# Two of three norms without their root: the first feed-forward and the gate take unscaled operands, and the root multiplies their products

## The chip, the cores and the metric

The kernel runs on one core of one Trainium2 chip. The metric is the device time of one execution in microseconds (us), median of the runs. Of the core's engines, TensorE (PE) multiplies matrices, VectorE (DVE) and ScalarE (ACT) work elementwise, GpSimd (POOL) works elementwise out of SBUF, and SyncE (SP) issues the loads of weights.

## The reference, cut to what matters

Two transformer blocks follow each other on 256 tokens of 1024 features. Only the end of the first block is touched:

```python
def rmsnorm(x, gain):
    return x * rsqrt(mean(x * x, axis=-1) + 1e-6) * gain

x = x + mix                                   # glu branch of the S5 mixer
a = relu(rmsnorm(x, norm_ffn) @ mlp_w1)       # 1024 -> 4096
x = x + (a * a) @ mlp_w2                      # 4096 -> 1024
gate = sigmoid(rmsnorm(x, norm_ple) @ ple_gate_w)
x = x + (p @ ple_w) * gate                    # then the second block, over x and ctx
```

The root is one number for each token, so it commutes with the matrix product over features, and with a relu, as it is positive.

## The kernel before

Activations are kept transposed: `x[:, k, t]` is feature tile k (8 of 128 features) and token t. Every fp32 product is made of three products of fp32r parts, hi by hi, lo by hi and hi by lo (`products` in `gemm_pe`, L2490 to L2492). `xh` and `xl` are the parts of the activations, `wh` and `wl` those of the weights.

**Weights.** They stream in tiles of 1 MB (8 k-tiles by 256 columns) through a ring `raw` of four slots. SP loads them in the order of the list `RINGSEQ` (`load`, L606 and L614), each as soon as the slot's tenant of four places before has been used. ACT copies half a tile to `wh` (`split_hi`, L799, 128x1024), POOL subtracts for `wl` (L2478), PE multiplies two half blocks of 24 products. Among the weights `RINGSEQ` has 48 blocks of the modulation matrix `w_ada` ("ada"). PE uses these straight from `raw` (`ada_block`, L649) in places fixed by hand. After the phases glu, mlp2 and ple stand three of them, the tail; a fourth block of the tail, which comes behind the next phase's first two weight tiles in the ring, is passed to `norm_pe` as `late`.

**Phases.** `glu` (8 tiles: gate and value in turn), `mlp1` (16), `mlp2` (16, four for one unit of output), `ple` (8: the gate's tile of 8 k-tiles and a small tile `ple_w` of 2 k-tiles in turn). On ACT, `gemm_act` walks through the tiles: first half of the split of the tile two ahead, then the tile's eviction (`evac`), then the second half of that split. An extra step for a tile (`before`) comes ahead of it. Two PSUM units of `gb` take turns, and PE waits until a unit was drained (`wait_drained`). `lead` lets the first half blocks of a phase take each k-tile as it becomes ready (`leading`).

**The norms.** Norm 0 is ahead of mlp1, norm 1 ahead of ple, norm 2 ahead of the second block. While the residuals are added, DVE squares features 0 to 5 (`squares`, L1073, L1079), and ACT squares the last two (`squares_act`, L875). Then, on PE, `norm_sums_pe` sums over features with eight products of one column (L946, L951), five unused products follow (L926), and `norm_spread_pe` spreads the root over all partitions into `mb[:, 0]` (L966). Between them DVE works the inverse root out in a chain of small operations (`rms_head_dve`, L1018 to L1002, the last writes `diag`). After the spread, `norm_dve` multiplies each of eight tiles of x by gain and root into the ring `sqr` (L1112), ACT makes `xh` (`operand_act`, L1094), DVE makes `xl` (L1123).

**Evictions.** In mlp1 ACT applies Relu out of PSUM to `th` (L2342) and so drains the unit, DVE squares to `pr` (L3028), ACT copies to `hidh` (L2345), DVE subtracts for `hidl` (L3030). In ple ACT applies Tanh out of PSUM (`pair_tanh`, L847); DVE multiplies with the tile of `ple_w` (L3006), adds to x (L3011), and squares.

**Beside the phase ple.** `context_transposes` runs on PE after its tiles 1, 3 and 7: after tile 1 `ada_select` (L663), which needs ACT's copy `ada_copy` (L657), and context transposes (L2746); after tile 3 more of these, once ACT copied the first ones to x (L2361); after tile 7 sums of context squares (L892), which need squares by ACT (L2366) and by POOL (L2460 to L2465). ACT does its part of that in `context_copy`, ahead of tiles 1, 3, 5 and 7.

Of the kernel before, what the change touches and what calls it, by code (L numbers as in the profile page):

```python
# [106 lines left out]
def build(nc, A, out, spill):  # L107
    ctx = ExitStack()
    with ctx:
# [119 lines left out]
        wsq = sqr[:, 2, SEQ:2 * SEQ]  # L229
        arena2 = part_m.mark[0]  # L230
# [150 lines left out]
        s_r = sem("relu_ready")  # L381
# [175 lines left out]
        HOME = {0: 40, 1: 40, 7: 40, "layer": 40}  # L557
# [544 lines left out]
        def norm_dve(dve, T1, n, gain, ring, dg, shift=None):  # L1102

            _, T, _ = NORMS[n]
            if n == 2:
                first_rms_dve(dve, T1)
            else:
                rms_dve(dve, T1, n, dg, D, EPS)
            for k in range(KD + 1):
                if k < KD:  # L1110
                    for i, part in enumerate(parts(T)):
                        ins = nc.vector.scalar_tensor_tensor(ring[:, k % 4, part], x[:, k, part], gain(k, i),  # L1112
                                                             mb[:, 0, part], ALU.mult, ALU.mult)
                        if i < len(parts(T)) - 1:
                            T1.add(ins)
                    ins.then_inc(s_xn, 1)
                if k:
                    dve.wait_ge(s_xh, op0[n] + k)
                    for i, part in enumerate(parts(T)):
                        here = home(n, T) if T == SEQ else part  # L1120
                        src, hi, lo = ring[:, (k - 1) % 4, part], xh[:, k - 1, here].bitcast(F32), xl[:, k - 1, here]
                        if shift is None:
                            ins = nc.vector.tensor_tensor(lo, src, hi, ALU.subtract)  # L1123
                        else:
                            ins = nc.vector.scalar_tensor_tensor(lo, src, shift(k - 1, i), hi,  # L1125
                                                                 ALU.add, ALU.subtract)
                        if i < len(parts(T)) - 1:
                            T1.add(ins)
                    ins.then_inc(s_xl, 1)

# [1086 lines left out]
        def _(act):  # L2217
# [117 lines left out]
            gemm_act(act, p_glu, pair_tanh(act, p_glu, SEQ), tail=lambda: squares_act(act, 0, sqr), split_first=False)  # L2335
            act.dma_start(pnat[:, :, :], A["p"][0, 0].rearrange("(a p) d -> p a d", p=P)).then_inc(s_p, 16)
            operand_act(act, 0, sqr)
# [10 lines left out]
            gemm_act(act, p_m2, lambda it, j: None, tail=lambda: squares_act(act, 1, sqr), split_first=False)  # L2348
# [4 lines left out]
            operand_act(act, 1, sqr)  # L2353
# [14 lines left out]
            gemm_act(act, p_pl, pair_tanh(act, p_pl, SEQ), context_copy,  # L2368
# [118 lines left out]
        def gemm_pe(pe, p, T, X, need=None, after=None, lead=()):  # L2487
# [23 lines left out]
            def turn(it):  # L2511
                for j in range(p.body):
# [8 lines left out]
                    for b in range(2):  # L2521
# [10 lines left out]
                        ins.then_inc(mm_done, 1)  # L2532
                    i = it * p.body + j
# [11 lines left out]
        def _(pe):  # L2545
# [159 lines left out]
            norm_pe(pe, 0, sqr, diag, lambda: ada_block(pe, ada_tail["glu"][3]))  # L2705
            gemm_pe(pe, p_m1, SEQ, X2(0, SEQ), operand(1), lead=THREE)
# [52 lines left out]
        def _(dve):  # L2759
# [236 lines left out]
            def gated_residual(p, T, more=None):  # L2996
# [3 lines left out]
                def turn(it):  # L3000
                    for j in range(0, p.body, 2):
                        s = (j // 2) % 2
                        wait_drained(dve, p, it, j, 1)
# [9 lines left out]
                        squares(D1, sqr, f, 2, slice(0, T), more=more)  # L3013
                for it in range(trips):
# [3 lines left out]

            modulation_part(dve, D1, 0)
            gated_residual(p_glu, SEQ)  # L3020
            norm_dve(dve, D1, 0, vec(V_NFFN), sqr, diag)
# [14 lines left out]
            step(v.tensor_tensor(msc[:, 0, 0, :, 0], msc[:, 0, 0, :, 0], vecs[:, V_NFIN:V_NFIN + 8], ALU.mult))  # L3036
            for u in range(4):
# [5 lines left out]
                squares(D1, sqr, 2 * u, 2, slice(0, SEQ))  # L3043
            for j in (0, 4):
                wait_drained(dve, p_m2, 1, j, 1)
            dve.sem_inc(s_res, 1)
            norm_dve(dve, D1, 1, vec(V_NPLE), sqr, diag)
            dve.wait_ge(s_ph, 1)
            v.tensor_tensor(ptl[:, :, :], gb[:, 3, :].rearrange("p (k t) -> p k t", k=2), pth[:, :, :].bitcast(F32),
                            ALU.subtract).then_inc(s_pl, 1)  # L3050
            D1.add(v.memset(gsq[:, :, 0], 1.0))
# [47 lines left out]
```

## Time and profile before

| | |
|---|---|
| median of 3 runs | 2043.73 us (2043.5 to 2045.62) |
| the profiled execution: time, span | 2041.48 us, 2039.7 us |
| PE busy | 95% of the span |
| DVE, ACT, POOL busy | 46%, 37%, 55% |
| granted TensorE clock, mean | 0.965 |

Times of the rows are microseconds from the start of the span. Glu's products run from 139.3 to 186.1, mlp1 from 198.3, mlp2 to 410.7, ple from 423.5 to 457.7. A granted clock of 1.00 is 2.4 GHz, 0.50 is 1.2 GHz. The end of a product is modelled, and a few records are missing.

### The profile page before, as it was taken

Reading aid. Unit: us, or ns where it says so; the run is one execution under the profiler, and the core shown is the slowest. Engines: PE = TensorE matmul, PEld = TensorE weight load, DVE = VectorE, ACT = ScalarE, POOL = GpSimd, SP = SyncE. Lnnn points to the kernel's source line nnn. Section 1 sums busy time; section 2 is a strip of 40 time slices with the busy share of each in tenths; the row PEclk is TensorE's granted clock in tenths of the full one; section 3 lists DMA queues with packets and bytes.
Section 4 is the critical chain, followed back from the end, with each engine's and each line's share of the span. In section 5 each row is a group of like instructions: output and inputs, shape, how many; then the busy total and the mean of one; then the engine's idle time right before and its main releaser. Section 6 shows DMA issues by size and latency. Waiting matters only on the chain.

```text
span 2039.7 us, 33055 instructions
## 1 busy us (share of the span) xinstructions
PE 1927.6 (95%) x13867; PEld 1697.2 (83%) x13867; DVE 932.9 (46%) x1677; ACT 750.5 (37%) x1209; POOL 1113.1 (55%) x611
## 2 busy tenths in 40 slices
PE   6879999989999999999999999999999998989997
PEld 4558899987988689878777888888898997989997
DVE  7955441164555693662344111113557756363112
ACT  4333443233233722452323222222335526434443
POOL 6536777764344544344352444444368754777885
PEclk7779999999999999899998999999999999999999
DMA  7376788876213032212421323322255331555653
GB/s 162 117 259 218 262 285 270 278 247 218 80 46 107 14 114 73 63 32 93 144 93 62 104 78 109 103 80 85 90 159 156 110 109 32 179 167 165 183 179 101
DMA packets 299706, 276.72 MB, mean 136 GB/s; under 512 B 19771, under 2 KB 296773, under 8 KB 299301
## 3 DMA queue, kind: packets, MB, share of 16 engines
q1 hardware_dynamic: 297044, 271.43, 42.3%
q10 hardware_dynamic: 2192, 2.77, 0.4%
q8 instruction: 110, 1.80, 0.4%
q0 software_dynamic: 320, 0.40, 0.1%
q14 instruction: 40, 0.32, 0.0%
HBM read 266.70 MB, written 4.19 MB: 133 GB/s over the span
## 4 chain that ended last, share of the span: by engine, by line
PE 83%; DVE 8%; ACT 3%; POOL 2%; issue 2%; DMA 2%; SPq 1%; DVEq 0%; ACTq 0%; POOLq 0%
PE gb L2490 18%; PE gb L2492 17%; PE gb L2491 17%; PE gb L1443 4%; PE gb L1445 4%; PE gb L1444 4%; PE gb L1667 3%; PE gb L1669 3%; PE gb L1668 3%; PE mb L649 2%; POOL wl L2478 2%; PE mb L1175 1%; ACT wh L799 1%; PE mb L1242 1%; DMA raw<-in_w_ada 1%
## 5 line engine op out<-in xcount | busy, mean ns | idle before, releaser
L2478 POOL TENSOR_TENSOR wl<-raw,wh 128x1024 fp32r<-128x1024 f32 (+3 forms) x452 | 980.9, 2188 | 836.5 <-ACT wh L799 836.3
L799 ACT CAST wh<-raw 128x1024 fp32r<-128x1024 f32 (+3 forms) x452 | 418.9, 938 | 738.4 <-PE gb L2492 357.1
L2490 PE MATMUL gb<-xh,wh 128*128 128x256 f32 (+1 forms) x1856 | 604.3, 326 | 16.5 <-DVE xl L1125 6.7
L2491 PE MATMUL gb<-xl,wh 128*128 128x256 f32 (+1 forms) x1856 | 599.9, 323 | 0.0
L2492 PE MATMUL gb<-xh,wl 128*128 128x256 f32 (+1 forms) x1856 | 599.6, 323 | 0.0
L2490 PEld LDWEIGHTS gb<-xh,wh 128*128 128x128 f32 x1856 | 352.3, 190 | 55.5 <-issue 14.9
L2492 PEld LDWEIGHTS gb<-xh,wl 128*128 128x128 f32 x1856 | 352.2, 190 | 27.7
L2491 PEld LDWEIGHTS gb<-xl,wh 128*128 128x128 f32 x1856 | 352.4, 190 | 27.2
L1443 PE MATMUL gb<-wh,xh 128*128 128x256 f32 x608 | 174.7, 287 | 1.4 <-POOL wl L2478 1.3
L1444 PE MATMUL gb<-wh,xl 128*128 128x256 f32 x608 | 172.9, 284 | 0.0
L1445 PE MATMUL gb<-wl,xh 128*128 128x256 f32 x608 | 172.8, 284 | 0.0
L1443 PEld LDWEIGHTS gb<-wh,xh 128*128 128x128 f32 x608 | 117.5, 193 | 3.3 <-issue 3.2
L1667 PE MATMUL gb<-fhh,wh 128*128 128x512 f32 (+1 forms) x352 | 118.2, 336 | 0.0
L1444 PEld LDWEIGHTS gb<-wh,xl 128*128 128x128 f32 x608 | 117.5, 193 | 0.3 <-issue 0.2
L1669 PE MATMUL gb<-fhh,wl 128*128 128x512 f32 (+1 forms) x352 | 117.8, 335 | 0.0
L1668 PE MATMUL gb<-fhl,wh 128*128 128x512 f32 (+1 forms) x352 | 117.7, 334 | 0.0
L1445 PEld LDWEIGHTS gb<-wl,xh 128*128 128x128 f32 x608 | 117.4, 193 | 0.0
L2166 DVE SCALAR_TENSOR_TENSOR x<-gb,mod,x 128x256 f32<-128x256 f32 x72 | 31.9, 480 | 167.5 <-PE gb L1669 136.5
L2490 PE MATMUL gb<-brh,wh 128*128 128x512 f32 (+1 forms) x256 | 87.3, 341 | 7.9 <-POOL wl L2478 4.3
L2491 PE MATMUL gb<-brl,wh 128*128 128x512 f32 (+1 forms) x256 | 87.0, 340 | 0.0
L2492 PE MATMUL gb<-brh,wl 128*128 128x512 f32 (+1 forms) x256 | 86.9, 340 | 0.0
L2188 DVE SCALAR_TENSOR_TENSOR pr<-th,gb 128x1024 f32<-128x1024 f32 (+1 forms) x22 | 21.0, 955 | 136.0 <-ACT th L1801 136.0
(460 smaller groups left out, 2924.0 us busy)
## 6 DMA issues: line engine op xcount, KB each, us to landing
raw<-in_w_in SPq DMA_DIRECT2D x62, 1024.0 KB, 5.3
raw<-in_w_ada SPq DMA_DIRECT2D x48, 1024.0 KB, 6.7
raw<-in_w_ffn SPq DMA_DIRECT2D x44, 1024.0 KB, 5.1
raw<-in_mlp_w SPq DMA_DIRECT2D x32, 1024.0 KB, 5.2
raw<-in_w_ffn SPq DMA_DIRECT2D x16, 768.0 KB, 4.6
raw<-in_w_ffn SPq DMA_DIRECT2D x16, 640.0 KB, 4.2
raw<-in_ssm_w_glu SPq DMA_DIRECT2D x8, 1024.0 KB, 6.3
raw<-in_w_out SPq DMA_DIRECT2D x8, 1024.0 KB, 5.1
```

The source lines that it names most:

```text
L649: ins = nc.tensor.matmul(o[c:c + 32, :], sc[:, k, 30 - 2 * b:62 - 2 * b], W[:, k, :], start=(b == 0 and k < 4), stop=(n == n1 - 1 and k >= 4))
L799: nc.scalar.copy(split_half(wh, p, j, h), raw_half(p, it, j, h)).then_inc(hi_ready, 1)
L1443: nc.tensor.matmul(g[:, t, :], xh[:, k, ts], H[:, k], start=(k == 0), stop=False)
L1444: nc.tensor.matmul(g[:, t, :], xl[:, k, ts], H[:, k], start=False, stop=False)
L1445: ins = nc.tensor.matmul(g[:, t, :], xh[:, k, ts], L[:, k], start=False, stop=(k == KD - 1))
L1667: nc.tensor.matmul(o, H[:, kk, :], XH, start=(k == 0), stop=False)
L1668: nc.tensor.matmul(o, H[:, kk, :], XL, start=False, stop=False)
L1669: ins = nc.tensor.matmul(o, L[:, kk, :], XH, start=False, stop=(k == kt - 1))
L2478: nc.gpsimd.tensor_tensor(split_half(wl, p, j, h), raw_half(p, it, j, h), split_half(wh, p, j, h).bitcast(F32), ALU.subtract)\
L2490: nc.tensor.matmul(o, H[:, k, :], XH, start=st, stop=False)
L2491: nc.tensor.matmul(o, H[:, k, :], XL, start=False, stop=False)
L2492: return nc.tensor.matmul(o, L[:, k, :], XH, start=False, stop=sp_)
```

## The change

- **Operands ahead of the root.** While glu's residuals (and mlp2's) are added, DVE multiplies each new tile of x by its gain alone (`operand_early_dve`), ACT makes `xh` (`operand_early_act`), DVE makes `xl` (`operand_early_lo_dve`). The columns of `xh` and `xl` for norm 0 move from 40 to 256, clear of those that glu still reads.
- **Sums and spread inside the next phase.** `norm_pe` with its five unused products goes. The tail's fourth ada block stands at once behind the other three; at mlp2's end only the four small transposes of p stand ahead of it. The eight sums stand ahead of k-tile 6 of the next phase's first tile, the spread behind the first half block of mlp1's second tile, or behind ple's second tile.
- **The root at the eviction.** DVE copies the spread root to SBUF (`rb`). In mlp1 DVE evicts (max with 0, times root) and ACT squares. In ple DVE evicts (times root) and ACT applies Tanh in place.
- mlp1 leads with two half blocks instead of three; ACT splits mlp1's and ple's first tile ahead of the last squares (`split_first`).

On PE, between glu and mlp1 (`raw,sc` is an ada block, `ones,sqr` a sum, `const,diag` the spread, `xh,wh` mlp1's first product). Before:

```order
L946 MATMUL mb<-ones,sqr 128x1 [waits squares_of_six_tiles_summed]
L946 MATMUL mb<-ones,sqr 128x1 x3
L951 MATMUL mb<-ones,sqr 128x1 [waits square_ready]
L951 MATMUL mb<-ones,sqr 128x1 x3
L926 MATMUL gb<-ones 128x256 x5
L966 MATMUL mb<-const,diag 128x128 [waits diagonal_ready]
L966 MATMUL mb<-const,diag 128x128
L649 MATMUL mb<-raw,sc 32x256 [waits landed1]
L649 MATMUL mb<-raw,sc 32x256 x7
L2490 MATMUL gb<-xh,wh 128x256 [waits weights_lo_ready,operand_lo,unit_drained1,unit_drained0]
```

On PE at the same place, of the change:

```order
L652 MATMUL mb<-raw,sc 32x256 [waits landed2]
L652 MATMUL mb<-raw,sc 32x256 x7
L652 MATMUL mb<-raw,sc 32x256 [waits landed1]
L652 MATMUL mb<-raw,sc 32x256 x7
L2531 MATMUL gb<-xh,wh 128x256 [waits operand_lo,weights_lo_ready,unit_drained0]
```

The ada block that waits for landed1 stands ahead of mlp1's first product in both; the sums, the unused products and the spread are gone from here. On PE, inside mlp1's first tile, of the change:

```order
L2532 MATMUL gb<-xl,wh 128x256
L2533 MATMUL gb<-xh,wl 128x256
L949 MATMUL mb<-ones,sqr 128x1 [waits squares_of_six_tiles_summed]
L949 MATMUL mb<-ones,sqr 128x1 x3
L954 MATMUL mb<-ones,sqr 128x1 [waits square_ready]
L954 MATMUL mb<-ones,sqr 128x1 x3
L2531 MATMUL gb<-xh,wh 128x256 [waits operand_lo]
```

The eight sums now stand between products of the phase. On ACT, in ple from the first tile's eviction on (`wh<-raw` is a split, `th` the gate, `adat` the copy for `ada_select`). Before:

```order
L799 CAST wh<-raw 128x1024 [waits half_block_multiplied,landed2]
L847 ACTIVATE th<-gb 128x512 [waits half_block_multiplied]
L799 CAST wh<-raw 128x1024 [waits half_block_multiplied,landed2]
L657 COPY adat<-mb 128x256 [waits ada_group_selected,ada_block_used]
L799 CAST wh<-raw 128x256 [waits half_block_multiplied,landed3] x2
```

On ACT at the same place, of the change:

```order
L802 CAST wh<-raw 128x1024 [waits half_block_multiplied,landed2]
L2408 ACTIVATE th<-th 128x512 [waits unit_drained0]
L802 CAST wh<-raw 128x1024 [waits half_block_multiplied,landed2]
L660 COPY adat<-mb 128x256 [waits ada_group_selected,ada_block_used]
L802 CAST wh<-raw 128x256 [waits half_block_multiplied,landed3] x2
```

The Tanh, which waited for products, now waits for DVE's eviction; the second half split and the copy for `ada_select` are still queued behind it.

The diff, cut to its core:

```diff
-        HOME = {0: 40, 1: 40, 7: 40, "layer": 40}
+        HOME = {0: SEQ, 1: 40, 7: 40, "layer": 40}
...
+        def operand_early_dve(dve, n, gain, k):
+
+            nc.vector.tensor_scalar(scaled[:, k % 4, :], x[:, k, 0:SEQ], gain(k, 0), None, ALU.mult).then_inc(s_xn, 1)
...
+        def root_to_sbuf_dve(dve, T1, n, dg):
+
+            rms_head_dve(dve, T1, n, dg, D, EPS)
+            dve.wait_ge(s_rb, n + 1)
+            T1.add(nc.vector.tensor_copy(rb, mb[:, 0, 0:SEQ]))
+            T1.wait()
...
             def relu(it, j):
-                multiplied(act, p_m1, it, j)
-                nc.scalar.activation(two(th, j % 2, SEQ), gview(p_m1, j, SEQ), ACT.Relu)\
-                    .then_inc(drained[unit(p_m1, j)[0]], 1)
+                wait_drained(act, p_m1, it, j, 1)
+                nc.scalar.activation(two(pr, j % 2, SEQ), two(th, j % 2, SEQ), ACT.Square).then_inc(s_r, 1)
...
-            operand_act(act, 1, sqr)
...
+            def scaled_tanh(it, j):
+                if j % 2 == 0:
+                    wait_drained(act, p_pl, it, j, 1)
+                    t = two(th, (j // 2) % 2, SEQ)
+                    nc.scalar.activation(t, t, ACT.Tanh, scale=0.5).then_inc(s_gt, 1)
...
-            norm_pe(pe, 0, sqr, diag, lambda: ada_block(pe, ada_tail["glu"][3]))
-            gemm_pe(pe, p_m1, SEQ, X2(0, SEQ), operand(1), lead=THREE)
+            ada_block(pe, ada_tail["glu"][3])
+
+            def first_mlp(it, j, k):
+                if it == 0 and j == 0:
+                    if k == 6:
+                        norm_sums_pe(pe, 0, sqr)
+                    pe.wait_ge(s_xl, 8 + k + 1)
+
+            def first_spread(it, j):
+                if it == 0 and j == 1:
+                    norm_spread_pe(pe, 0, diag)
+            gemm_pe(pe, p_m1, SEQ, X2(0, SEQ), first_mlp, lead=THREE[0:2], mid=first_spread)
...
-            norm_pe(pe, 1, sqr, diag, lambda: ada_block(pe, ada_tail["mlp2"][3]))
+            ada_block(pe, ada_tail["mlp2"][3])
...
                     if j == 0:
+                        if k == 6:
+                            norm_sums_pe(pe, 1, sqr)
                         pe.wait_ge(s_xl, 16 + k + 1)
...
                 if i == 1:
+                    norm_spread_pe(pe, 1, diag)
                     ada_select(pe, 2)
...
-                        wait_drained(dve, p, it, j, 1)
+                        if following is None:
+                            multiplied(dve, p, it, j)
+                            v.tensor_tensor(two(th, s, T), gview(p, j, T),
+                                            rb.unsqueeze(1).to_broadcast([P, 2, T]), ALU.mult)\
+                                .then_inc(drained[unit(p, j)[0]], 1)
+                            dve.wait_ge(s_gt, 2 * it + j // 2 + 1)
...
-                    wait_drained(dve, p_m1, it, j, 1)
-                    v.tensor_tensor(two(pr, s, SEQ), two(th, s, SEQ), two(th, s, SEQ), ALU.mult).then_inc(s_r, 1)
+                    multiplied(dve, p_m1, it, j)
+                    v.scalar_tensor_tensor(two(th, s, SEQ), gview(p_m1, j, SEQ), 0.0,
+                                           rb.unsqueeze(1).to_broadcast([P, 2, SEQ]), ALU.max, ALU.mult)\
+                        .then_inc(drained[unit(p_m1, j)[0]], 1)
```

## Rows read from the trace of the kernel before

**Rows 1.** Chain that ended last, glu to mlp1: start, length, what was followed
```profile
186.11 1.91 PE mb L649 x32
188.04 8.31 DMA raw<-in_w_ada
196.39 1.93 PE mb L649 x16
198.33 0.51 PE gb L2490
```

**Rows 2.** Timeline of PE between glu and mlp1: start, length, instruction, idle before it
```profile
188.77 1.05 PE L946 MATMUL mb<-ones,sqr 128*128 128x1 f32 x8
...
190.58 2.40 PE L926 MATMUL gb<-ones 128*128 128x256 f32 x10
194.08 0.71 PE L966 MATMUL mb<-const,diag 128*128 128x128 f32 x4 [1.10 <-DVEq L1023]
```

**Rows 3.** Chain that ended last, mlp2 to ple
```profile
413.53 8.00 DMA raw<-in_w_ada
421.58 1.94 PE mb L649 x16
```

**Rows 4.** Stretches: length, busy of PE, PEld, DVE, ACT, POOL, clock, DMA, GB/s
```profile
196.00:198.00 2.00, 1.61 (x16) 0.59 (x16) 1.97 (x3) 0.42 (x2) 2.00 (x2) 0.58 1.09 386
198.00:200.00 2.00, 2.00 (x13) 1.75 (x9) 2.00 (x2) 0.29 (x1) 1.69 (x1) 0.56 1.08 384
```

**Rows 5.** Timeline of DVE, root of norm 0: first of 15 operations and last, then a product
```profile
190.75 0.16 DVE L1018 TENSOR_SCALAR rs<-mb 128x2 f32<-128x2 f32 x1 [3.12 <-PE mb L951]
...
193.55 0.42 DVE L1002 SCALAR_TENSOR_TENSOR diag<-gb,rs 128x256 f32<-128x256 f32 x1
194.83 0.87 DVE L1112 SCALAR_TENSOR_TENSOR sqr<-x,vecs,mb 128x256 f32<-128x256 f32 x2 [0.86 <-PE mb L966]
```

**Rows 6.** Chain that ended last, mlp1's first eviction
```profile
206.86 0.13 PE gb L2492
...
208.65 2.51 DVE pr L3028
...
212.83 2.39 POOL wl L2478
```

**Rows 7.** Timeline of PE: the first products after two waits for weights
```profile
215.27 0.38 PE L2490 MATMUL gb<-xh,wh 128*128 128x256 f32 x1 [0.74 <-POOL wl L2478]
309.10 0.39 PE L2490 MATMUL gb<-hidh,wh 128*128 128x256 f32 x1 [0.64 <-POOL wl L2478]
```

**Rows 8.** Timeline of ACT in ple
```profile
429.84 1.05 ACT L799 CAST wh<-raw 128x1024 fp32r<-128x1024 f32 x1 [1.94 <-PE gb L2492]
430.80 0.59 ACT L847 ACTIVATE th<-gb 128x512 f32<-128x512 f32 x1
432.22 0.38 ACT L657 COPY adat<-mb 128x256 f32<-128x256 f32 x1
456.38 0.60 ACT L847 ACTIVATE th<-gb 128x512 f32<-128x512 f32 x1 [4.14 <-PE gb L2492]
457.40 0.62 ACT L2366 ACTIVATE cxsq<-x 128x512 f32<-128x512 f32 x1
```

**Rows 9.** Timeline of PE in ple: the first instruction after each of three waits
```profile
432.65 0.30 PE L663 MATMUL mb<-const,adat 128*128 128x32 f32 x1 [1.12 <-ACT adat L657]
442.35 0.33 PE L2746 MATMUL mb<-const,cxnat 128*128 128x128 f32 x1 [1.13 <-ACT x L2361]
459.69 0.24 PE L892 MATMUL mb<-ones,cxsq 128*128 128x1 f32 x1 [1.94 <-POOLq L2465]
```

**Rows 10.** Timeline of DVE: a pair in glu; ple's third pair, first and last operation
```profile
174.70 0.69 DVE L3006 SCALAR_TENSOR_TENSOR pr<-th,gb 128x512 f32<-128x512 f32 x1 [4.47 <-PE gb L2492]
...
450.68 0.69 DVE L3006 SCALAR_TENSOR_TENSOR pr<-th,gb 128x512 f32<-128x512 f32 x1 [3.04 <-PE gb L2492]
...
457.00 1.41 DVE L1079 TENSOR_TENSOR sqr<-sqr 128x512 f32<-128x512 f32 x1
```

More of the change, by code:

```diff
@@ L229, in build @@
         wsq = sqr[:, 2, SEQ:2 * SEQ]
+        scaled = sqr[:, :, SEQ:2 * SEQ]
+        rb = sqr[:, 3, SEQ:2 * SEQ]
         arena2 = part_m.mark[0]
@@ L380, in build @@
         s_pn = sem("p_transposed")
-        s_r = sem("relu_ready")
+        s_r = sem("scaled_relu_squared")
+        s_gt = sem("scaled_gate_tanh")
         s_rq = sem("relu_squared")
@@ L1129, in norm_dve, with operand_early_lo_dve, operand_early_act @@
                     ins.then_inc(s_xl, 1)
+        def operand_early_dve(dve, n, gain, k):
+            nc.vector.tensor_scalar(scaled[:, k % 4, :], x[:, k, 0:SEQ], gain(k, 0), None, ALU.mult).then_inc(s_xn, 1)
+        def operand_early_lo_dve(dve, n, k):
+            dve.wait_ge(s_xh, op0[n] + k + 1)
+            nc.vector.tensor_tensor(xl[:, k, home(n, SEQ)], scaled[:, k % 4, :], xh[:, k, home(n, SEQ)].bitcast(F32),
+                                    ALU.subtract).then_inc(s_xl, 1)
+        def operand_early_act(act, n, k0, k1):
+            for k in range(k0, k1):
+                act.wait_ge(s_xn, op0[n] - KD + k + 1)
+                nc.scalar.copy(xh[:, k, home(n, SEQ)], scaled[:, k % 4, :]).then_inc(s_xh, 1)
+        def root_to_sbuf_dve(dve, T1, n, dg):
[3 more added lines that the diff above has]
+            T1.wait()
         def vec(col):
@@ L2334, in _, with glu_operand, glu_tail @@
             ada_copy(act, 0)
-            gemm_act(act, p_glu, pair_tanh(act, p_glu, SEQ), tail=lambda: squares_act(act, 0, sqr), split_first=False)
+            def glu_operand(it, j):
+                if j % 2 and it + j > 1:
+                    operand_early_act(act, 0, 4 * it + j - 3, 4 * it + j - 1)
+            def glu_tail():
+                operand_early_act(act, 0, 6, 8)
+                squares_act(act, 0, sqr)
+            gemm_act(act, p_glu, pair_tanh(act, p_glu, SEQ), glu_operand, tail=glu_tail)
             act.dma_start(pnat[:, :, :], A["p"][0, 0].rearrange("(a p) d -> p a d", p=P)).then_inc(s_p, 16)
-            operand_act(act, 0, sqr)
             def relu(it, j):
-                multiplied(act, p_m1, it, j)
-                nc.scalar.activation(two(th, j % 2, SEQ), gview(p_m1, j, SEQ), ACT.Relu)\
-                    .then_inc(drained[unit(p_m1, j)[0]], 1)
+                wait_drained(act, p_m1, it, j, 1)
+                nc.scalar.activation(two(pr, j % 2, SEQ), two(th, j % 2, SEQ), ACT.Square).then_inc(s_r, 1)
                 act.wait_ge(s_r, 4 * it + (j + 1))
@@ L2347, in _, with mlp_operand, mlp_tail @@
             ada_copy(act, 1)
-            gemm_act(act, p_m2, lambda it, j: None, tail=lambda: squares_act(act, 1, sqr), split_first=False)
+            def mlp_operand(it, j):
+                u = 2 * it + j // 4
+                if u and j % 4 == 2:
+                    operand_early_act(act, 1, 2 * u - 2, 2 * u)
+            def mlp_tail():
+                operand_early_act(act, 1, 6, 8)
+                squares_act(act, 1, sqr)
+            gemm_act(act, p_m2, lambda it, j: None, mlp_operand, tail=mlp_tail)
             act.wait_ge(s_pn, 1)
@@ L2485, in build, with gemm_pe @@
         THREE = ((0, 0), (0, 1), (1, 0))
-        def gemm_pe(pe, p, T, X, need=None, after=None, lead=()):
+        def gemm_pe(pe, p, T, X, need=None, after=None, lead=(), mid=None):
             def products(o, H, L, k, XH, XL, st, sp_):
@@ L2532, in turn @@
                         ins.then_inc(mm_done, 1)
+                        if mid is not None and b == 0:
+                            mid(it, j)
                     i = it * p.body + j
@@ L2994, in _, with gated_residual @@
                     gelu_lo(d - 1)
-            def gated_residual(p, T, more=None):
+            def gated_residual(p, T, more=None, following=None):
                 trips = p.n // p.body
@@ L3013, in turn @@
                         squares(D1, sqr, f, 2, slice(0, T), more=more)
+                        if following is not None:
+                            following(f)
                 for it in range(trips):
@@ L3017, in gated_residual, with operand_behind, tiles @@
                 dve.sem_inc(s_res, 1)
+            def operand_behind(n, gain):
+                def tiles(f):
+                    for k in range(f, f + 2):
+                        operand_early_dve(dve, n, gain, k)
+                    for k in range(f - 2 if f else 0, f if f < 6 else KD):
+                        operand_early_lo_dve(dve, n, k)
+                return tiles
             modulation_part(dve, D1, 0)
-            gated_residual(p_glu, SEQ)
-            norm_dve(dve, D1, 0, vec(V_NFFN), sqr, diag)
+            gated_residual(p_glu, SEQ, following=operand_behind(0, vec(V_NFFN)))
+            root_to_sbuf_dve(dve, D1, 0, diag)
             def hid_turn(it):
@@ L3043, in _ @@
                 squares(D1, sqr, 2 * u, 2, slice(0, SEQ))
+                last_operand(2 * u)
             for j in (0, 4):
```

7 lines of the change are left out of this document (5 added, 2 removed).

## The prediction

> **What bounds the kernel now.** The table of busy shares says first that PE works 95% of the span, so that only its waits, its low clock and work added to it can move the time. I then followed the chain that ended last through the end of the first block. At mlp1's start it does not run over the norm. It goes from the tail's ada blocks to a load of `w_ada` that ends at 196.39, over the fourth ada block (1.93 us) to mlp1's first product at 198.33 [rows 1]. At ple's start it is the same: the load ends at 421.58, and an ada block of 1.94 us follows [rows 3]. The timeline of PE shows what stands under that wait: the sums from 188.77, the unused products from 190.58, the spread at 194.08, ended by 194.79 [rows 2], 1.6 us before the load. The reader is to see that the norm ends early here, by a small margin, and that the load ends last. Each load is issued when the ring's slot is free, which the tail's own blocks on PE decide (188.04 and 413.53, where the chain turns to the load), not the norm.
>
> After the starts, PE waits at five places: twice for weights [rows 7], and in ple for the copy `adat`, for the context's copy and for POOL's squares of the context [rows 9].
>
> **The two starts.** The change takes sums, spread, root and unused products out of this stretch, and DVE's first operands with them. All that stood beside the load. The fourth ada block stays ahead of the first product and waits for the same load, so both starts stay: 0 us won. The operands are made during glu and mlp2 now. DVE there waits 4.47 us between pairs [rows 10], ACT is busy for 37% of the span, and the last operands have until 198.33. I cost them at nothing; if that cover were gone, a late split would show as a wait for `wl` such as [rows 7], 0.7 us each.
>
> The idle time ahead of the fourth block grows from 1.6 us to the whole of about 7.5 us. Its restart already runs at a low clock: 0.58 and 0.56 in the four microseconds from 196 [rows 4], which costs 4 times 0.43, 1.7 us. So the unused products did not keep the clock up, and I put 0 us here, with one more such stretch (1.7 us) at each start as the upper end. The Trainium skill, "TensorE: Matmul & The Clock Gate", section on HAM oscillation, says that a long enough wait for a DMA brings the clock down, so that what follows begins cold. By that rule taken alone the removal of the filling products would add 1.7 us at each start, 3.4 us in all; by the rows it adds nothing, since the start is cold before.
>
> **mlp1.** Sums and spread now take PE's time between products: 190.58 less 188.77 is 1.8 us for the eight sums, 0.7 us for the spread [rows 2]: +2.5 us that the load hid before. Against that, PE's wait of 0.74 us for `wl` [rows 7] should go. It came from ACT's queue: the second half split of the third tile stands behind an eviction in which DVE took 2.51 us [rows 6]. Now the root decides that eviction. The first sum begins after 36 products of the first tile, about 203.3. From the first sum to DVE's start are 1.98 us (188.77 to 190.75), the root takes 3.22 us (190.75 to 193.97) [rows 2, 5], so it is ready at 208.5, while PE reaches the spread at about 209.4. The spread takes 0.75 us to reach DVE, the copy of the root some 0.45 (half of 0.87, [rows 5]), the product 0.69 [rows 10], ACT's Square and copy 0.6 each, the split 1.05 [rows 8], POOL's half 2.4 [rows 6]: 215.9. PE needs it at 209.4 plus spread, two half blocks of 2.9 and an ada block of 1.0, 216.9. One microsecond is left, so the wait goes: -0.74. The same for the wait of 0.64 us at mlp2's start, where DVE's square of the same kind stood in ACT's way: -0.64. Elsewhere in mlp1 PE had no wait, so a shorter eviction gives nothing. Together +2.5 - 0.74 - 0.64 = **+1.1 us**.
>
> **ple.** Here the change puts a wait in front of a queue. ACT's order there is: half split, Tanh, half split, copy `adat`. The Tanh began at 430.80 and PE got `adat` at 432.65, 1.85 us later [rows 8, 9]. Now the Tanh waits for DVE's product with the root. The leading products ended by 429.84 [rows 8], the sums begin 12 products (1.4 us) earlier, 428.4. Root ready: 428.4 + 1.98 + 3.22 = 433.6. Spread to DVE 0.75, copy 0.45, product 0.69: 435.5. Plus 1.85: 437.4. PE, which had its sums and spread meanwhile (2.5 us, covered by this), resumes at 437.4 instead of 432.65: +4.8 us, some 3 of them idle. Next come the other waits of [rows 9]. The context's copy stands behind the next Tanh, and that now has DVE's 0.69 us and a handoff ahead: +0.74. The third chain, POOL's squares, starts from the split behind the Tanh after that: +0.74 again, so POOL alone would be done at 459.69 + 6.3 = 466.0. ACT's squares of the context stand behind the fourth Tanh (456.38 to the end of the squares at 458.02, 1.64 us, [rows 8]), and that now waits for DVE's product, queued behind the third pair's work, 450.68 to 458.41, 7.7 us [rows 10]. Moved by 5.5 us this pair ends at 463.9; with 0.69 and 1.64 it is 466.3. So PE's sums of the context come at 466.3 instead of 459.69: **+6.6 us** from the start of ple on. Behind it the sums of the context and three ada blocks take PE several microseconds, in which the last residual is added; the next norm moves as a whole.
>
> **Clock inside ple.** The wait of some 3 us before `adat` has no counterpart in the trace of before. Its lower end is 0 (the shorter waits of [rows 9] are shorter than it), nothing is won. The upper end is one low stretch as in [rows 4], 1.7 us. I take the upper end, since in [rows 2] waits of 1.1 and 1.6 us with a spread between them were enough for a low clock.
>
> **The sum.** +1.1 + 6.6 = +7.7, with the clock +9.4 us. Against the profiled execution, 2041.48 us, that is 2050.9. It lies 2.25 us below the median of the runs, 2043.73; the forecast for the median is **2053.1 us**, slower by 0.46%. What this kernel's measurement can tell from no change is about 0.2%, 4.1 us.
>
> **The rivals.**
> 1. *Nothing is lost in ple's later waits.* The wait of 1.13 us and that of 1.94 us [rows 9] end at points that may be set by something that does not move. Then they take up 3.1 us of the 4.8, and the two steps of 0.74 and the clock's 1.7 fall away: +1.1 + 1.7 = +2.8, 2046.5, within 0.2%. For it: 3 us of idle PE lie there. Against it: both chains go back to products of the same phase through ACT's queue, as in [rows 8], so they move with it.
> 2. *The loads come earlier, and not slower.* If the load of the fourth ada block ended earlier than at 196.39 and 421.58, the early operands would let the products start at once. I grant operands at about 191 in mlp1 (estimated from glu's end at 186.1 and the few operations of the last pair), and 3 us at ple's start. Then -7.5 - 3 + 7.7 = -2.8, about 2041. It decides from some 4 us of earlier landing at each start. Against it: the load waits for the slot that the tail's second block frees, and PE's order up to there is unchanged; the chain gives it 8 us in both places [rows 1, 3].
> 3. *The clock falls more often.* One low stretch more at each start: +9.4 + 3.4 = +12.8, 2056.5. For it: PE now idles without a break before each start. Against it: the starts are cold before the change.
>
> **Numbers.** Forecast 0.62, rival 1 0.18, rival 2 0.07, rival 3 0.13. Rivals 2 and, in part, 1 are left out of the range: from 2046.5, which takes in rival 1's time, to 2057, rival 3's. The forecast's own spread, with or without the low stretch, is 2051.4 to 2053.1. Slower by over 0.2% is above 2047.8: forecast, rival 3 and a small part of rival 1, 0.80. Same: most of rival 1 and about half of rival 2, 0.16. Faster: 0.04, if the loads come earlier and ple's waits stay away.
>
> **What would show it.** Right: PE's last wait before mlp1 and ple still ends with a load of `w_ada`, about 10 us behind glu's and mlp2's ends; eight sums inside the first tiles, with no wait of 0.74 after them; a wait of about 3 us before the product with `adat`, ended by ACT; longer waits than 1.13 and 1.94 after it. Wrong: a start of mlp1 less than 8 us behind glu's last product, or `adat` in time at the end of ple's first small tile. A new wait for `wl` in glu or mlp2 would say that the early operands are not free.

## The result, and the profile after

The changed kernel takes **2056.54 us** (median of 5 runs, 2049.44 to 2058.22) against 2043.73 for the kernel before in the same comparison: a ratio of 1.0053, 95% interval 1.0034 to 1.0071, so 7 to 14.5 us slower. Its profiled execution has a span of 2052.0 us and a mean granted clock of 0.959; before 2039.7 and 0.965. The 12.3 us between the spans are what the stages below add up to. One execution of all the runs, the profiled one of run 9 at 4753.98 us, took over twice the time of the others and is left out of that run's ratio and of every reading of a trace.

The timeline of PE in the changed kernel at the two starts (start, length, engine, line, what, [idle time ahead of it and what ended it]). L652 is the ada block, L949 and L954 the sums, L969 the spread:

```profile
182.84 2.80 PE L652 MATMUL mb<-raw,sc 128*32 128x256 f32 x48
192.33 1.08 PE L652 MATMUL mb<-raw,sc 128*32 128x256 f32 x8 [6.70 <-DMA raw<-in_w_ada]
...
200.48 0.95 PE L949 MATMUL mb<-ones,sqr 128*128 128x1 f32 x8
201.29 1.03 PE L954 MATMUL mb<-ones,sqr 128*128 128x1 f32 x8
206.58 0.61 PE L969 MATMUL mb<-const,diag 128*128 128x128 f32 x4
...
413.15 0.66 PE L2771 MATMUL gb<-const,x 128*128 128x128 f32 x4
418.97 1.93 PE L652 MATMUL mb<-raw,sc 128*32 128x256 f32 x16 [5.16 <-DMA raw<-in_w_ada]
421.51 0.55 PE L2531 MATMUL gb<-xh,wh 128*128 128x256 f32 x1 [0.60 <-issue]
```

Read against [rows 1 to 3]: the fourth ada block still waits for the load of `w_ada` at both starts. At mlp1's start nothing ends later than that load. At ple's start the block ends at 420.90, and the first product follows 0.60 us later. It needs both halves of its tile's `wl` (`leading`), and POOL's second half ends at 421.41:

```profile
418.87 2.54 POOL L2519 TENSOR_TENSOR wl<-raw,wh 128x1024 fp32r<-128x1024 f32 x1
```

In the kernel before that half ended at 422.87, 0.57 us ahead of the first product. In runs 4, 5 and 10 the first product also starts 0.1 us behind it.

The sums, which stood beside the load, now stand at 200.48 between products. The waits of 0.74 and 0.64 us for `wl` [rows 7] have no counterpart after.

The same timeline in ple, which answers to [rows 9]:

```profile
428.36 0.95 PE L949 MATMUL mb<-ones,sqr 128*128 128x1 f32 x8
429.17 1.03 PE L954 MATMUL mb<-ones,sqr 128*128 128x1 f32 x8
...
433.57 0.71 PE L969 MATMUL mb<-const,diag 128*128 128x128 f32 x4 [0.43 <-DVEq L1026]
437.62 1.06 PE L666 MATMUL mb<-const,adat 128*128 128x32 f32 x4 [3.34 <-ACT adat L660]
...
451.13 1.09 PE L2802 MATMUL mb<-const,cxnat 128*128 128x128 f32 x8 [1.89 <-ACT x L2397]
...
463.17 0.39 PE L2531 MATMUL gb<-xh,wh 128*128 128x256 f32 x1 [0.97 <-POOL wl L2519]
469.32 0.58 PE L895 MATMUL mb<-ones,cxsq 128*128 128x1 f32 x4 [1.66 <-ACT cxsq L2402]
```

Who made `adat` late: DVE copies the root, then evicts the first gate pair.

```profile
434.32 0.42 DVE L1154 COPY sqr<-mb 128x256 f32<-128x256 f32 x1 [0.86 <-PE mb L969]
...
435.01 0.69 DVE L3061 TENSOR_TENSOR th<-gb,sqr 128x512 f32<-128x512 f32 x1
```

ACT waits for that with the Tanh, and has a half split and the copy of `adat` queued behind it.

```profile
435.74 0.63 ACT L2408 ACTIVATE th<-th 128x512 f32<-128x512 f32 x1 [3.21 <-DVE th L3061]
436.27 1.03 ACT L802 CAST wh<-raw 128x1024 fp32r<-128x1024 f32 x1
437.21 0.36 ACT L660 COPY adat<-mb 128x256 f32<-128x256 f32 x1
```

The windows of 2 us behind that wait (window, its length, busy time and count of PE, PEld, DVE, ACT, POOL, granted clock, DMA share, GB/s) show the clock:

```profile
436.00:438.00 2.00, 0.38 (x2) 0.38 (x2) 1.53 (x3) 2.00 (x5) 0.62 (x1) 0.85 0.00 0
438.00:440.00 2.00, 2.00 (x11) 2.00 (x11) 2.00 (x1) 0.18 (x1) 2.00 (x2) 0.50 0.00 0
440.00:442.00 2.00, 2.00 (x12) 2.00 (x11) 1.93 (x3) 0.00 (x0) 1.90 (x3) 0.50 0.27 86
442.00:444.00 2.00, 2.00 (x11) 2.00 (x11) 0.18 (x1) 0.00 (x0) 0.00 (x0) 0.50 1.05 372
444.00:446.00 2.00, 2.00 (x18) 2.00 (x17) 0.00 (x0) 0.89 (x1) 0.00 (x0) 0.95 0.60 206
```

PE is busy in full from 438 to 444, at 0.50, with 11 or 12 products in 2 us where the full clock has 19 to 21. And the first 14 us from each start's fourth ada block on, in the changed kernel:

```profile
192.33:206.33 14.00, 14.00 (x102) 12.73 (x103) 2.74 (x15) 1.05 (x1) 4.36 (x3) 0.78 0.82 290
418.97:432.97 14.00, 13.39 (x92) 12.05 (x92) 5.61 (x17) 1.74 (x3) 4.37 (x4) 0.71 0.68 245
```

The same windows of the kernel before:

```profile
196.39:210.39 14.00, 14.00 (x112) 12.63 (x112) 9.38 (x15) 3.99 (x8) 5.49 (x3) 0.88 0.79 270
421.58:435.58 14.00, 12.88 (x102) 11.42 (x103) 11.08 (x21) 6.45 (x14) 7.64 (x5) 0.88 0.61 218
```

Fourteen microseconds at 0.78 and 0.71 instead of 0.88 are 1.4 and 2.4 us of lost work.

**Where the 12.3 us are**, stage by stage on PE's timeline, before to after:

| stage | before | after | difference |
|---|---|---|---|
| up to glu's end (the same products on PE) | 186.04 | 182.84 | -3.2 |
| glu's end to the end of mlp1's third tile | 32.27 | 34.09 | +1.8 |
| rest of mlp1 | 86.03 | 86.69 | +0.7 |
| mlp2 | 106.34 | 105.51 | -0.8 |
| mlp2's end to ple's first product | 12.76 | 12.38 | -0.4 |
| ple's first product to the product with `adat` | 9.21 | 16.11 | +6.9 |
| on to the second transposes of the context | 9.70 | 13.51 | +3.8 |
| on to the sums of the context | 17.34 | 18.19 | +0.9 |
| on to the second block's first product | 17.98 | 20.15 | +2.2 |
| the rest of the program | 1562.0 | 1562.5 | +0.5 |

The first line is not shown to be the change's. It arises before glu's product with `adat`, and kernels with the same code up to there reach glu's end at 182.85 (run 3) to 189.90 (run 8).

### The profile page after: what moved, and what is told of

It is laid out like the page before. It is cut to its first block, busy times and chain, and to the rows that moved or that the text cites. A ratio compares the mean times of both kernels' runs of the same rounds, so it can differ in the third digit from the quotient of the medians.

```text
span 2052.0 us, 33023 instructions
## 1 busy us (share of the span) xinstructions
PE 1928.0 (94%) x13847; PEld 1700.7 (83%) x13847; DVE 935.3 (46%) x1683; ACT 751.8 (37%) x1209; POOL 1113.0 (54%) x611
## 4 chain that ended last, share of the span: by engine, by line
PE 84%; DVE 9%; ACT 2%; DMA 2%; issue 2%; POOL 1%; SPq 1%; DVEq 0%; ACTq 0%
PE gb L2531 18%; PE gb L2532 18%; PE gb L2533 18%; PE gb L1469 4%; PE gb L1471 4%; PE gb L1470 4%; PE gb L1694 3%; PE gb L1695 3%; PE gb L1693 3%; PE mb L652 2%; PE mb L1201 1%; PE mb L1268 1%; DMA raw<-in_w_ada 1%; ACT wh L802 1%; PE gb L1190 1%
## 5 line engine op out<-in xcount | busy, mean ns | idle before, releaser
L2531 PEld LDWEIGHTS gb<-xh,wh 128*128 128x128 f32 x1856 | 355.7, 192 | 54.2 <-issue 14.6
```

The source lines that it names most:

```text
L2531: nc.tensor.matmul(o, H[:, k, :], XH, start=st, stop=False)
```

## The experiments

All ratios are to the kernel before, measured beside it; 0.001 is 2.04 us. The theories: **Q**, the loss is ACT's queue behind a Tanh that waits for the root; **P**, it is the place of sums and spread; **C**, it is the clock behind longer idling at the starts; **H**, the columns of `xh` and `xl` set the products' pitch. The rival to Q and P: the new evictions themselves cost.

**1. Norm 0 alone as changed** (operands, sums and eviction of mlp1; the norm ahead of ple as before). The edit is the parts of the diff that name norm 0, `HOME`, `relu` and `hid_turn`.

> Only the norm ahead of mlp1 is as changed; the norm ahead of ple is as before. By the stage sums of the two profiles (start of mlp1 +1.8, rest of mlp1 +0.7, start of mlp2 -0.8) this half costs about 1.7 us, so 2045.5 us by the comparison with the kernel before (2044.5 to 2047). By the prediction's own terms (+2.5 for sums and spread, -0.74 and -0.64 for the waits, +1.7 for one low-clock stretch if it falls here) 1.1 to 2.8 us. A rival, that the early operands of the first norm hamper glu itself (VectorE and ScalarE then have more to do in each pair of tiles), would show as a longer stretch from glu's first product to its last, by over 1 us, and as 2048 us or more.

Measured: ratio 0.9997 (0.9985 to 1.0009). This half costs nothing that can be measured, 1.8 us at most by the interval. Glu isn't hampered: from the product with `adat` in glu to glu's end it is 40.8 us in this kernel as in the kernel before.

**2. Norm 1 alone as changed** (the rest of the diff).

> Only the norm ahead of ple is as changed; the norm ahead of mlp1 and mlp1's eviction are as before. If the loss lies in ple's first tiles, as the stage sums of the two profiles say (-1.0 at the start, +7.5, +3.8, +0.9, +2.2), this kernel is at about 2054 to 2057 us, and the two halves add up to the whole change. If the two halves interact (the clock's state carried from mlp1's start to ple's), it is below 2050 us. The profile should again show PE waiting over 3 us for ScalarE's copy of adat in ple's second tile.

Measured: 1.0051 (1.0033 to 1.0069), the whole loss. From ple's first product to the second block's first it takes 64.1 us (before 54.2, changed kernel 68.0), with a wait of 3.34 us for `adat`, 1.87 for the context's copy, 0.98 and 1.65 behind it. The halves add up.

**3. The operands' columns alone.**

```diff
-        HOME = {0: 40, 1: 40, 7: 40, "layer": 40}
+        HOME = {0: SEQ, 1: 40, 7: 40, "layer": 40}
```

> The kernel before with one number changed: the operands of mlp1 lie from column 256 of xh and xl in place of column 40. If the place of the operand sets the pitch of the products (theory H), the 48 products of a single tile of mlp1 take 5.94 us in place of 5.86 and mlp1 as a whole about 0.7 us more: 2044.4 us, and the stage sums of the first norm's half are explained without the evictions. If the place is nothing to PE, pitch and time stay (2043.7 us), and the slower tiles of mlp1 come from the new eviction.

Measured: 0.9993 (0.9978 to 1.0008), too coarse for 0.7 us. The trace tells it: two ada blocks of mlp1 with a single tile between them, of this kernel,

```profile
215.25 1.07 PE L649 MATMUL mb<-raw,sc 128*32 128x256 f32 x16
222.19 1.07 PE L649 MATMUL mb<-raw,sc 128*32 128x256 f32 x16
```

and of the kernel before:

```profile
218.31 1.07 PE L649 MATMUL mb<-raw,sc 128*32 128x256 f32 x16
225.20 1.07 PE L649 MATMUL mb<-raw,sc 128*32 128x256 f32 x16
```

6.94 us against 6.89 for the same 48 products and block (6.83 in other places of the kernel before), and 11.70 against 11.46 to 11.59 for the products of a double tile. The rest of mlp1 takes 86.68 us here, 86.69 in the changed kernel and 86.03 before, and 85.64 in run 7, which has the column 40 with the eviction. So H holds: the +0.7 in the rest of mlp1 is the column, not the eviction.

**4. `adat` copied ahead of the first Tanh.** The first context transposes move one tile on, since the wait for `adat` had also kept them behind DVE's reading of the spread root in the same PSUM bank.

```diff
-                if 4 * it + j == 1:
+                if 4 * it + j == 0:
                     ada_copy(act, 2)
...
-                if i not in (1, 3):
+                if i not in (2, 3):
                     return
-                c = (i - 1) // 2
+                c = i - 2
                 if c == 0:
                     pe.wait_ge(s_cx, 16)
+                    pe.wait_ge(s_gt, 1)
```

> The changed kernel with the copy of adat ahead of the first Tanh in ScalarE's queue, and the first four context transposes one tile later (after the root is in SBUF), since nothing else would order them behind its reading. If ScalarE's queue behind the Tanh is what ple loses (theory Q), the wait of 3.34 us for adat goes, and with it the low clock that follows it (about 3.3 us): 2 to 6.6 us less than the changed kernel, so 2050 to 2054.5 us. If the transposes then wait, or VectorE's late gate products hold the banks, the same time is lost one tile later, and the kernel stays at 2056 us, with a wait at the third or fourth tile in place of the one at the second.

Measured: 1.0025 (1.0009 to 1.0042), about half of the loss gone; its interval and the changed kernel's just overlap. PE in ple, of this kernel:

```profile
431.17 0.71 PE L969 MATMUL mb<-const,diag 128*128 128x128 f32 x4 [0.41 <-DVEq L1026]
431.72 0.53 PE L666 MATMUL mb<-const,adat 128*128 128x32 f32 x4
433.36 0.39 PE L2531 MATMUL gb<-xh,wh 128*128 128x256 f32 x1 [1.11 <-DVE th L3062]
...
444.10 1.09 PE L2803 MATMUL mb<-const,cxnat 128*128 128x128 f32 x8 [0.99 <-ACT x L2397]
```

The wait of 3.34 us is gone. The next late thing is DVE's eviction, which frees the bank: 1.11 us. The ten microseconds from 430 have a mean clock of 0.83 here; the six from 438 in the changed kernel are at 0.50. From ple's first product to the second block's 60.3 us, 7.7 less than in the changed kernel. Q holds, for about half of the loss.

**5. Filling products where PE idles** ahead of both fourth ada blocks.

```diff
+            all_drained(pe, p_glu)
+            unused_products(12)
             ada_block(pe, ada_tail["glu"][3])
...
+            unused_products(10)
             ada_block(pe, ada_tail["mlp2"][3])
```

> The changed kernel with products that nobody reads put where PE now idles before each fourth ada block: 12 of them behind glu, 10 behind the p transposes, at 0.48 us each 5.8 and 4.8 us of the 8.0 and 5.2 us that it idles there. They change nothing else. If the low clock at the two starts comes from that idling (theory C), the first tiles of mlp1 and of ple run at full clock: 6.1 and 8.2 us of work at the low clock become half of that, 3 and 4 us less, so about 2049.5 us by the comparison with 2056.5 (2048 to 2053 for a part of it). If the clock falls there for another reason, or the loss is ScalarE's queue alone, it stays within 1 us of the changed kernel.

Measured: 1.0033 (1.0017 to 1.0048), 4.1 us less than the changed kernel's ratio, though the intervals overlap. PE had idled 6.70 us ahead of the first block, not 8.0. The starts of this kernel, PE's timeline (an unused product leaves two records):

```profile
187.33 5.45 PE L929 MATMUL gb<-ones 128*128 128x256 f32 x24
195.04 1.93 PE L652 MATMUL mb<-raw,sc 128*32 128x256 f32 x16 [2.26 <-DMA raw<-in_w_ada]
...
415.16 4.48 PE L929 MATMUL gb<-ones 128*128 128x256 f32 x20
421.53 1.07 PE L652 MATMUL mb<-raw,sc 128*32 128x256 f32 x16 [1.89 <-DMA raw<-in_w_ada]
```

The first 14 us from each block on have a mean clock of 0.88 and 0.88, as before the change. From glu's end to the second block's first product this trace has 304.8 us, the changed kernel's 306.6: 1.9 of the 4.1 us. C gets support, but not at both starts alike: see the fourth point below. The wait for `adat` is 3.33 us here too, so C and Q cost apart from each other.

**6. Sums, root and spread ahead of the fourth ada block again**, for both norms; unscaled operands and the new evictions stay.

```diff
-            ada_block(pe, ada_tail["glu"][3])
+            norm_pe(pe, 0, sqr, diag, lambda: ada_block(pe, ada_tail["glu"][3]))
...
-            ada_block(pe, ada_tail["mlp2"][3])
+            norm_pe(pe, 1, sqr, diag, lambda: ada_block(pe, ada_tail["mlp2"][3]))
```

(and the calls of sums and spread inside the two phases go; `norm_pe` brings its five unused products back; ACT splits the two first tiles behind the last squares again; DVE takes the root ahead of `ptl`).

> The changed kernel with the sums of squares, the root and its spread ahead of the fourth ada block again (in the time in which its load is awaited), for both norms; operands without the root, and the root multiplied into the products, stay. If the place of the sums is the loss (theories P and Q: 2.1 us of sums and spread per norm on PE's path, and the root late for the first Tanh and so for adat), almost all of it goes: within 1.5 us of the kernel before. If the multiplication at the eviction is the loss (one more VectorE operation of 0.69 us per gate pair, and ScalarE's Tanh behind it), it stays over 5 us slower than before.

Measured: 1.0008 (0.9996 to 1.002), 1.6 us more than before. Nearly all of the loss is gone, and the rival, that the evictions are the loss, falls. But the edit takes away P, Q and C at once: PE idles only 1.84 and 0.77 us ahead of the fourth blocks again, and the first 14 us from them have a clock of 0.89 and 0.88. So it doesn't tell the three apart; runs 4, 5 and 9 do that. Ple still takes 58.0 us instead of 54.2.

**7. The eviction of mlp1 alone**, in the kernel before: DVE takes max(0) out of PSUM, ACT squares.

```diff
-                    v.tensor_tensor(two(pr, s, SEQ), two(th, s, SEQ), two(th, s, SEQ), ALU.mult).then_inc(s_r, 1)
+                    v.tensor_scalar(two(th, s, SEQ), gview(p_m1, j, SEQ), 0.0, None, ALU.max)\
+                        .then_inc(drained[unit(p_m1, j)[0]], 1)
...
-                nc.scalar.activation(two(th, j % 2, SEQ), gview(p_m1, j, SEQ), ACT.Relu)\
-                    .then_inc(drained[unit(p_m1, j)[0]], 1)
+                nc.scalar.activation(two(pr, j % 2, SEQ), two(th, j % 2, SEQ), ACT.Square).then_inc(s_r, 1)
```

> The kernel before with mlp1's eviction alone as in the change: VectorE takes max(0) out of PSUM, ScalarE squares. If the waits for wl at mlp1's fourth tile and at mlp2's start (0.74 and 0.64 us before, both gone in the changed kernel) go because of the eviction, they go here too and the kernel is 1.4 us faster than before (2042.3 us, a ratio of 0.9993, at the edge of what the rounds can tell; the trace decides). If they went because glu's operands are early, they stay.

Measured: **0.998 (0.9967 to 0.9992), 2044.68 us beside 2048.03**: faster than both kernels. PE's timeline has no wait between these two ada blocks of this kernel, where [rows 7] had 0.74:

```profile
211.00 1.07 PE L649 MATMUL mb<-raw,sc 128*32 128x256 f32 x16
217.83 1.07 PE L649 MATMUL mb<-raw,sc 128*32 128x256 f32 x16
```

The 0.64 at mlp2's start is gone too. So both waits went by the eviction; in run 2, with the old one, the first is there again with 0.73. The groups of DVE in mlp1 (line, engine, operation, names, shape, count, then busy time and mean ns) show why, of the kernel before

```profile
L3028 DVE TENSOR_TENSOR pr<-th 128x512 f32<-128x512 f32 x14 | 27.1, 1933 | 37.5 <-ACT th L2342 37.5
```

and of this one:

```profile
L3027 DVE TENSOR_SCALAR th<-gb 128x512 f32<-128x512 f32 x15 | 10.4, 690 | 32.1 <-PE gb L2491 32.0
```

The operation between ACT's two steps takes 0.69 us instead of 1.93. More than the 1.4 us of the waits isn't accounted for by the trace: from glu's end to ple's first product it is 237.2 us, 0.2 less than before, with a lower clock at mlp1's start (0.79 over 14 us).

**8. That eviction, and more unused products** behind the sums of norms 0 and 1 (7 instead of 5) and behind the spread (3).

```diff
-            unused_products(5)
+            unused_products(5 if late is None else 7)
             norm_spread_pe(pe, n, dg)
+            if late is not None:
+                unused_products(3)
```

> The kernel before with that eviction, and with 7 unused products in place of 5 behind the sums of the two norms and 3 more behind the spread, where PE waits for the root (1.1 us) and the load (0.7 to 1.6 us). If the one low-clock stretch at each start comes from those two waits together, it goes at both: 3.4 us less than before besides the 1.4 us of the eviction, 2039 us by the comparison with 2043.7. If the clock falls by what lies before them, nothing changes, and if the extra products run past the load's landing the kernel loses up to 1 us at each start.

Measured: 0.9992 (0.998 to 1.0003). Both starts run at a clock of 1.00 in its profile, and glu's end to ple's first product takes 235.6 us, 1.6 less than in run 7. But ple and the norm behind it take 1.1 us more, and the time is no better than with the eviction alone. Inside mlp1's first tile PE waits 0.17 and 1.12 us for DVE's `xl` there, which it did not in the kernel before. A clock won at the starts didn't show in the total.

**9. Both remedies of the changed kernel at once** (the edits of runs 4 and 5).

> Both remedies of the changed kernel at once: adat's copy ahead of the first Tanh (alone a ratio of 1.0025 to the kernel before), and products that nobody reads where PE idles before the fourth ada blocks (alone 1.0033; the changed kernel 1.0053). If ScalarE's queue (Q) and the low clock at the two starts (C) are separate losses, the gains of 5.7 and 4.1 us add up and the kernel is at a ratio of about 1.0005 (1.000 to 1.0015), 2045 us by the comparison with 2043.7. If both remedies work by the same thing, the clock in ple's first tiles, it stays at 1.002 to 1.0025.

Measured: 1.0009 (0.9994 to 1.0025): the two gains add up, and Q and C account for nearly all of the loss. Sums and spread still stand between products here, so P's price and the gain by mlp1's eviction (run 7) together leave 1.8 us, 5.1 at most by the interval.

**10. The gate's half with sums, root and spread early** (run 2 with the second edit of run 6).

> The kernel before with the operands of ple early and without the root, and the root multiplied into the gate's products, but with sums, root and spread where they were, ahead of the fourth ada block; the norm ahead of mlp1 and its eviction as before. What is left is the price of the gate's eviction: one VectorE operation of 0.69 us more for each gate pair with ScalarE's Tanh behind it. By the stage sum of ple in the run with early sums for both norms (58.0 us from ple's first product to that of the second block, 54.2 before) 2 to 4 us more than before, a ratio of 1.001 to 1.002. If the early operands hamper mlp2, its stretch grows by over 1 us; if neither costs anything, the ratio is 1.000 and the whole loss of this half lay in the place of the sums.

Measured: 1.0008 (0.9992 to 1.0023), just under what was expected, and not to be told from no change. Its trace has ple at 58.5 us. PE's waits in ple, of this kernel:

```profile
429.45 0.63 PE L666 MATMUL mb<-const,adat 128*128 128x32 f32 x4 [1.30 <-ACT adat L660]
...
439.91 1.43 PE L2793 MATMUL mb<-const,cxnat 128*128 128x128 f32 x6 [1.88 <-ACT x L2393]
...
459.74 0.58 PE L895 MATMUL mb<-ones,cxsq 128*128 128x1 f32 x4 [1.60 <-ACT cxsq L2398]
```

With the root in time, `adat` is waited for 1.30 us, as before the change (1.12), but the context's copy 1.88 instead of 1.13 [rows 9]: that is the price of one more DVE operation ahead of the Tanh. Behind that wait the clock is low too: 0.51 from 440 to 443.

**11. Norm 0's half with sums, root and spread early** (run 1 with the first edit of run 6).

> The kernel before with mlp1's operands early and without the root, and the root and max(0) in one VectorE operation out of PSUM, but with sums, root and spread ahead of the fourth ada block; the norm ahead of ple as before. Against the eviction alone (a ratio of 0.998) it has the column 256 of the operands on top (0.7 us by its own run's trace) and mlp1's operands ready before the load. If the load alone sets mlp1's start, the ratio is 0.998 to 0.999 and no better than the eviction alone; if early operands let mlp1 start sooner, below 0.998.

Measured: 0.9983 (0.9965 to 1.0001), no better than the eviction alone. Its fourth ada block still waits 1.46 us for the load: early operands gain nothing, as the load sets the start. Against run 1 (0.9997), whose sums and spread stand between products, it is 2.9 us less. That fits P's 2.1 us of PE time in mlp1, but the two intervals overlap.

## Why the prediction was right, and where a step missed

The direction and most of the mechanism held: 2053.1 us forecast, 2056.54 measured, inside the range. By the time alone, rival 3 (2056.5) is nearer than the forecast. The 7 to 14.5 us of the comparison take in both sums, the forecast's +9.4 and rival 3's +12.8, and leave out rivals 1 and 2. So the steps have to tell:

1. **The starts.** That the load ends last and nothing is won holds at mlp1's start (6.70 us of waiting for it). At ple's start the block waits 5.16 us for it, but POOL's `wl` ends last. The chain's load of `w_ada` was 7.46 and 6.94 us long in place of 8.31 and 8.00 [rows 1, 3], which gave back 0.9 us at mlp1's start and 1.1 at ple's, and there the wait for POOL took 0.6 again. The three starts of mlp1 with an idle PE (changed kernel, runs 1 and 4) have the fourth block 9.5, 9.1 and 9.6 us behind glu's end; before it was 10.35, with filling products in the same place (run 5) 10.4, and 10.2 to 11.1 in all others. Why the load is shorter beside an idle PE stays open.
2. **mlp1, +2.5 - 0.74 - 0.64.** The sums take PE 1.7 us, the spread some 0.4: +2.1. Both waits went, and run 7 shows that the eviction did it. Not foreseen: the column of the operands, +0.7 (run 3). The diff shows `HOME`, and I gave it no price. Run 1 puts the half at nothing measurable.
3. **`adat`, +4.8.** Forecast from ple's first product to its use: 14.0 us; measured 16.1. The sums came 6.85 us behind the first product where I had 4.96. These 1.9 us are the low clock: 0.59 from 421.5 to 428.4. From the Tanh's start to `adat`'s use it is 1.88 us, forecast 1.85. So the queue was read rightly, and run 4, which reorders it, gives back 5.7 us with the clock that hangs on it.
4. **"The unused products did not keep the clock up", 0 us,** is the step that missed, as far as the runs tell. I argued from the low clock at 196 to 200 [rows 4] that the start is cold anyway; in the changed kernel's trace the low clock cost 1.4 and 2.4 us more. In ple the three starts behind unbroken idling (changed kernel, runs 2 and 4) have 0.71, 0.87 and 0.78 over their first 14 us; the nine others that have a trace have 0.88 to 1.00. At mlp1 the three such starts (changed kernel, runs 1 and 4) have 0.78, 0.89 and 0.90, and the others 0.76 to 1.00, so there nothing can be told apart. These are single executions, and 0.87 lies next to 0.88. The filling products gained 4.1 us alone and 3.3 beside run 4's edit (run 9), both with overlapping intervals. Rival 3 was nearer in this. The Trainium skill, "TensorE: Matmul & The Clock Gate", section "HAM oscillation", says that a long enough wait for a DMA brings the clock down. Ple's starts lean that way (0.71 and 0.78 in two of three), and mlp1's starts neither bear it out nor speak against it.
5. **The clock inside ple, +1.7.** It fell behind the wait for `adat`, as taken, and for longer: the windows from 436 to 446 give 6.8 us at half clock, 3.4 us lost. In runs 2 and 4 it was about half of that.
6. **The later waits, +0.74 and +0.74 or so.** The context's copy: 1.13 to 1.89, +0.76. The sums of the context: 0.97 and 1.66 in place of 1.94, +0.7; ACT's squares end last there instead of POOL's, as worked out. But the sign I named, a wait longer than 1.94, did not come: it is 1.66, and the 0.97 is a new wait for `wl` (463.17). Rival 1 falls.
7. **The norm behind ple** was said to move as a whole; it is 2.2 us longer. Run 1, whose ple is unchanged, has 19.6 us there and run 10 19.6, against 18.0 before: it changes between executions, and is not shown to be the change's.

The terms I missed (clock at the starts 3.3, 1.4 at mlp1's and 1.9 up to ple's sums; clock in ple 1.7; column 0.7; POOL at ple's start 0.6; the last norm 2.2) are 8.5 us. Those in the other direction (3.2 before glu's end, 1.9 by earlier loads, 0.4 in the spread and others of this size) are 5.5. That leaves about the 2.9 us by which the spans differ from the forecast. So that it came so near is partly luck, the more as the 3.2 and the 2.2 are not shown to be the change's.

## What to carry to other kernels

Before moving a norm's root behind the product, see whether the norm is what the start waits for. Here it stood beside a load, so its sums became work on the busiest engine, and the late root stalled an in-order queue with unrelated copies behind it. Before an eviction is made to wait for something late, list what stands behind it on its engine: one copy ahead of the Tanh was worth about half of the loss. And test the parts of a change apart: the eviction that came along with this one is faster alone (0.998, 0.9967 to 0.9992) than either kernel, though the trace explains only part of that.

## What the runs showed of the hardware

- **DVE waits for POOL.** In [rows 6] DVE's square of `th`, with both inputs in SBUF, takes 2.51 us from 208.65 on while POOL's subtraction runs from 208.20 to 210.60 (the line below); it ends 0.55 us behind POOL. Of the 16 such squares of mlp1 in the kernel before the shortest, which starts 0.07 us ahead of POOL's end, takes 0.69 us, and the median 2.04. The operation of the same size out of PSUM takes 0.69 (run 7). The Trainium skill, "SBUF — State Buffer", section "SBUF: two separate sides", says that a DVE operation with two inputs in SBUF and a POOL operation that reads SBUF take a shared port pair in turn, each for its whole instruction. These rows agree with it.

```profile
208.20 2.40 POOL L2478 TENSOR_TENSOR wl<-raw,wh 128x1024 fp32r<-128x1024 f32 x1 [8.51 <-ACT wh L799]
```

- **The operand's column has a price.** With `xh` and `xl` read from column 256 instead of 40, the same 48 products and one ada block take 6.94 us instead of 6.83 or 6.89 (run 3, and all runs with the new column), 0.7 to 1.6% more. No run shows why.
- **The clock moves from one execution to the next.** With the same code at ple's start, the first 14 us had 0.88 (before, run 11) and 1.00 (runs 1, 3). A stage of one profile can be off by 1.7 us for this alone.
